# Expert selection two steps ahead, a ring of 22 expert weights, and their first loads issued earlier

**Trace summary.** One profiled execution on the slowest core, in us unless ns is written; L12 is line 12 of the kernel. 1 busy time (PEld: TensorE's weight loads), 2 busy tenths in 40 slices (PEclk: granted clock), 3 DMA queues, 4 the chain that ended last, 5 costly groups with the idle time before them and its releaser, 6 DMA issues.

```text
span 2206.6 us, 36692 instructions
## 1 busy us (share of the span) xinstructions
PE 2012.3 (91%) x14311; PEld 1620.0 (73%) x14315; DVE 937.9 (43%) x1869; ACT 744.4 (34%) x1188; POOL 698.1 (32%) x558
## 2 busy tenths in 40 slices
PE   7989999999999999999999987759999999879866
PEld 6779899998889999987768763324678687734424
DVE  5562436606633456327744341112267553512212
ACT  5554443345645443422323122112223221222212
POOL 6556648885656568810012000000000020000000
PEclk9999999999999999999989988879999999899988
DMA  7335335553444355553300369998423102697793
GB/s 227 103 109 172 115 128 182 179 188 109 134 135 153 115 165 183 169 174 115 115 39 1 129 269 418 421 420 305 162 92 138 39 1 115 259 390 312 293 420 165
DMA packets 196269, 405.95 MB, mean 184 GB/s; under 512 B 18515, under 2 KB 143846, under 8 KB 171286
## 3 DMA queue, kind: packets, MB, share of 16 engines
q1 hardware_dynamic: 192374, 390.20, 48.2%
q0 software_dynamic: 3744, 13.63, 1.6%
HBM read 400.53 MB, written 3.28 MB: 183 GB/s over the span
## 4 chain that ended last, share of the span: by engine, by line
PE 73%; DVE 7%; DMA 7%; ACT 4%; SPq 3%; issue 2%; DVEq 2%; ACTq 1%; POOL 0%; POOLq 0%
PE ps L1009 10%; PE ps L1010 9%; PE ps L1011 9%; PE ps L1340 9%; PE ps L1694 6%; DMA weight_ring<-in_w 5%; SPq L919 3%; PE ps L1605 3%; PE ps L1716 3%; DMA last_pair<-in_w 1%; PE ps L1083 1%; PE ps L1544 1%; DVEq L2231 1%; PE ps L1554 1%; PE ps L1724 1%
## 5 line engine op out<-in xcount | busy, mean ns | idle before, releaser
L2188 POOL TENSOR_TENSOR weight_ring<-weight_ring 128x512 fp32r<-128x512 f32 (+1 forms) x466 | 629.6, 1384 | 316.7 <-ACT weight_ring L1790 297.1
L1009 PE MATMUL ps<-weight_ring 128*128 128x256 f32 x1824 | 531.9, 292 | 19.0 <-DVE acts L2305 8.4
L1011 PE MATMUL ps<-weight_ring 128*128 128x256 f32 x1568 | 442.3, 282 | 0.0
L1010 PE MATMUL ps<-acts,weight_ring 128*128 128x256 f32 x1472 | 418.3, 284 | 0.0
L1009 PEld LDWEIGHTS ps<-weight_ring 128*128 128x128 f32 x1824 | 347.9, 191 | 32.7 <-issue 27.8
L1011 PEld LDWEIGHTS ps<-weight_ring 128*128 128x128 f32 x1568 | 301.3, 192 | 0.0
L1010 PEld LDWEIGHTS ps<-acts,weight_ring 128*128 128x128 f32 x1472 | 281.6, 191 | 1.9 <-issue 1.4
L1790 ACT ACTIVATE weight_ring<-weight_ring 128x2048 fp32r<-128x2048 f32 x128 | 238.7, 1883 | 84.9 <-PE ps L1011 75.7
L1340 PE MATMUL ps<-acts,weight_ring 128*128 128x272 f32 x896 | 212.8, 396 | 2.7 <-ACTq L2138 1.4
L2210 POOL CAST row_of<-slot_token 128x1 uint32 (+1 forms) x26 | 5.0, 190 | 635.5 <-PE ps L1672 426.4
L1340 PEld LDWEIGHTS ps<-acts,weight_ring 128*128 128x128 f32 x896 | 170.5, 191 | 40.8 <-issue 2.4
(11 more groups left out here) (465 smaller groups left out, 3723.2 us busy)
## 6 DMA issues: line engine op xcount, KB each, us to landing
weight_ring<-in_w SPq DMA_DIRECT2D x120, 1024.0 KB, 23.4
weight_ring<-in_w_gate_up SPq DMA_DIRECT2D x44, 1024.0 KB, 5.1
acts<-in_w SPq DMA_DIRECT2D x40, 1024.0 KB, 25.4
weight_ring<-in_w_in SPq DMA_DIRECT2D x16, 2048.0 KB, 9.0
weight_ring<-in_x_wkv SPq DMA_DIRECT2D x16, 1024.0 KB, 5.3
weight_ring<-in_w_down SPq DMA_DIRECT2D x16, 1024.0 KB, 5.0
h_area<-in_w SPq DMA_DIRECT2D x16, 1024.0 KB
last_pair<-in_w SPq DMA_DIRECT2D x16, 1024.0 KB, 24.4
```

The lines of the kernel that those rows point to most:

```text
L1009: nc.tensor.matmul(o, wh, xh, start=start, stop=False)
L1010: nc.tensor.matmul(o, wh, xr, start=False, stop=False)
L1011: return nc.tensor.matmul(o, wr, xh, start=False, stop=stop)
L2188: nc.gpsimd.tensor_tensor(r12(w), w, r12(high[:, n % HIGH, part]).bitcast(F32), ALU.subtract).then_inc(rest_ready, 1)
```

**Timings so far.**

| what | value |
|---|---|
| median of three runs | 2215.17 us (2214.48 to 2221.32) |
| the profiled execution | 2208.44 us, its span 2206.6 us |
| TensorE matmuls busy | 2012.3 us, 91% of the span |
| VectorE / ScalarE / GpSimd busy | 937.9 / 744.4 / 698.1 us |
| read from device memory | 400.53 MB, 183 GB/s over the span |
| chain that ended last | PE 73%, DVE 7%, DMA 7%, ACT 4%, SPq 3% |

**Task.**

```python
def hier_moe(h, w_grp, b_grp, w_rtr, b_rtr, w1, w3, w2):
    ...
    grp_prob = jax.nn.softmax((t @ w_grp).astype(F32) + b_grp, axis=-1)
    g_prob, g_sel = lax.top_k(grp_prob, 1)
    exp_logits = ((t @ w_rtr).astype(F32) + b_rtr).reshape(-1, N_GROUPS, EXP_PER_GROUP)
    in_grp = jnp.take_along_axis(exp_logits, g_sel[:, :, None], axis=1)[:, 0]
    e_prob, e_sel = lax.top_k(jax.nn.softmax(in_grp, axis=-1), TOP_K_IN_GROUP)
    gate = g_prob * e_prob / jnp.sum(e_prob, -1, keepdims=True)
    ...
    hid = jax.nn.silu(jnp.einsum('td,edf->tef', t, w1)) * jnp.einsum('td,edf->tef', t, w3)
    y = jnp.einsum('tef,efd->td', hid * combine[..., None].astype(hid.dtype), w2)
    return y.reshape(bsz, seq, d)

def second_block(...):
    ...
    for l in range(DEPTH):
        proj = h @ w_in[l]
        ...
        o_dn = deltanet_group(...)
        o_sa = dsa_group(...)
        mix = jnp.concatenate([o_dn, o_sa.astype(o_dn.dtype)], axis=-1) @ w_out[l]
        h = layer_norm(DEEPNORM_ALPHA * h + mix, ln1_g[l], ln1_b[l])
        ffn = hier_moe(h, w_grp[l], b_grp[l], w_rtr[l], b_rtr[l], w1[l], w3[l], w2[l])
        h = layer_norm(DEEPNORM_ALPHA * h + ffn, ln2_g[l], ln2_b[l])
    return h[:, N_META:]
```

**Change tried.** The tokens of a step are selected two steps ahead. The slots of that selection are computed between the two halves of the down products, not between the two halves of the additions, and VectorE copies them out between its two halves. Ahead of the loop two selections are made, not three, the first rows are turned before the second selection, and the first step numbers of the groups come from one product with a triangle and a sum, not from eight additions in turn. The ring has 22 places, the two new ones in an area that held nothing else; 18 loads are issued before h is turned back to rows, 12 in the kernel before, each behind the last reader of what it overwrites. The scratch for dynamic DMA is set to 2048. In the first block and the mixer, some orders change too: two memory tiles and one square root earlier, and two output tiles computed together as their heads arrive. The hunks on the order of the memory tiles are cut.

```diff
@@ -138,7 +138,7 @@
 
 
         XW = 2048
-        XS = 20
+        XS = 22
         RING_W = SLOTS * SLOT_W
         ring = two_views("weight_ring", [P, SLOTS, SLOT_W])
         acts = two_views("acts", [P, 4 * KT * S2])
@@ -151,8 +151,8 @@
         ones = sb("ones", [P, P])
         eps6 = sb("eps6", [P, 1])
         gains = sb("gains", [P, 113 + 2 * 81])
-        std = sb("std", [P, S2])
-        rstd = sb("rstd", [P, S2])
+        spare = sb("spare", [P, 4096])
+        std, rstd = spare[:, 4096 - 2 * S2:4096 - S2], spare[:, 4096 - S2:4096]
         yT = sb("yT", [P, KT, S2])
         first = ExitStack()
         memn = sb("memn", [P, KT, S1], stack=first)
@@ -283,13 +283,14 @@
         score_area = score[:, :, :].rearrange("p n t -> p (n t)")
         e_pair, tok_iota = score_area[:, 0:2 * DE], score_area[:, 2 * DE:2 * DE + 9 * 32]
         e_silu, e_hid = e_pair[:, 0:DE], e_pair[:, DE:2 * DE]
+        up_to = e_out[:, 0:64].rearrange("p (g h) -> p g h", g=8)
         started = e_pair[:, 0:MAX_STEPS * 8].rearrange("p (s g) -> p s g", g=8)
         e_rest = z_gate[:, :, :].rearrange("p h t -> p (h t)")[:, 0:DM]
 
         e_hidT = acts[:, 16 * XW - RING_W:16 * XW - RING_W + 2 * P].rearrange("p (f c) -> p f c", f=2)
         second.close()
 
-        X_PLACE = (4, 5, 6, 7, 8, 9, 10, 11, 0, 1, 2, 3, 12, 13, 14, 15)
+        X_PLACE = {s: x for s, x in zip((0, 1, 2, 3, 4, 5, 6, 7, 8, 9, 10, 11, 18, 19, 14, 15), (4, 5, 6, 7, 8, 9, 10, 11, 0, 1, 2, 3, 12, 13, 14, 15))}
 
         def expert_slot(g, m):
...
@@ -301,10 +302,13 @@
 
         def expert_weights(g, m, n=1):
 
-            if expert_slot(g, m) >= 18:
-                at = (expert_slot(g, m) - 18) * XW
+            if expert_slot(g, m) >= 20:
+                at = (expert_slot(g, m) - 20) * XW
+                return spare[:, at:at + n * XW]
+            if expert_slot(g, m) in (12, 13):
+                at = (expert_slot(g, m) - 12) * XW
                 return last_pair[:, at:at + n * XW]
-            if expert_slot(g, m) >= 16:
+            if expert_slot(g, m) in (16, 17):
                 at = DM + (expert_slot(g, m) - 16) * XW
                 return h_area[:, at:at + n * XW]
             at = X_PLACE[expert_slot(g, m)] * XW
...
@@ -729,7 +733,7 @@
 
         def up_use(s, l, nth):
 
-            return s * 3 + (3 * l + 3 + nth)
+            return s * 3 + (2 * l + 2 + nth)
 
         def row_use(s, l, nth):
 
@@ -918,40 +922,38 @@
                             src = A["w2_2"][l, 4 * g + m - 8].rearrange("(p k) n -> p (k n)", p=P)
                         sp.dma_start(expert_weights(g, m), src).then_inc(expert_in[pair_of(g, m)], 16)
 
-                    for g in range(8):
-                        for m in ((0, 1, 4, 5, 6, 7, 2, 3, 8, 9, 10, 11) if g == 0 else range(12)):
+                    for tile, places in ((("sv", l, 2), ((0, 0), (0, 1), (1, 8))),
+                                         (("od", l, 2), ((0, 4), (0, 5), (0, 6), (0, 7), (1, 6))),
+                                         (("aO", l, 2), ((0, 2), (0, 3))),
+                                         (("wo", l, 7), ((0, 8), (0, 9), (0, 10), (0, 11), (1, 7))),
+                                         (("mu", l, 0), ((1, 5),)), (("va", l, 0), ((1, 2),)), (("rt", l), ((1, 1),))):
+                        b, u = tiles[tile]
+                        sp.wait_ge(full[b], u)
+                        for g, m in places:
+                            expert_load(g, m)
+                    b, u = tiles[("ht", l, 2, 1)]
+                    sp.wait_ge(full[b], u)
+                    sp.wait_ge(htok_ready, 6 * (l + 1))
+                    for n, (t0, L) in enumerate(TOK):
+                        sp.dma_start(h_rows[t0:t0 + L, :], h_tok[0:L, n, :]).then_inc(rows_out, 16)
+                    sp.wait_ge(comb_ready, l + 1)
+                    expert_load(1, 3)
+                    expert_load(1, 9)
+                    sp.wait_ge(rows_out, 48 * (l + 1))
+                    expert_load(1, 4)
+                    b, u = tiles[("rk", l)]
+                    sp.wait_ge(full[b], u)
+                    expert_load(1, 0)
+                    for g in range(1, 8):
+                        for m in range(10 if g == 1 else 0, 12):
                             g0, m0 = divmod(12 * g + m - XS, 12)
-                            if g == 0 and m == 0:
-                                b, u = tiles[("sv", l, 2)]
-                                sp.wait_ge(full[b], u)
-                            elif g == 0 and m == 4:
-                                b, u = tiles[("od", l, 2)]
-                                sp.wait_ge(full[b], u)
-                            elif g == 0 and m == 2:
-                                b, u = tiles[("aO", l, 2)]
-                                sp.wait_ge(full[b], u)
-                            elif g == 0 and m == 8:
-                                b, u = tiles[("wo", l, 7)]
-                                sp.wait_ge(full[b], u)
-                            elif g == 1 and m == 0:
-                                b, u = tiles[("ht", l, 2, 1)]
-                                sp.wait_ge(full[b], u)
-                                sp.wait_ge(htok_ready, 6 * (l + 1))
-                                for n, (t0, L) in enumerate(TOK):
-                                    sp.dma_start(h_rows[t0:t0 + L, :], h_tok[0:L, n, :]).then_inc(rows_out, 16)
-                                sp.wait_ge(comb_ready, l + 1)
-                            elif g == 1 and m == 4:
-                                sp.wait_ge(rows_out, 48 * (l + 1))
-                            elif g == 1 and m == 6:
-                                b, u = tiles[("rk", l)]
-                                sp.wait_ge(full[b], u)
-                            elif g0 >= 0 and (m0 == 0 or (g0, m0) == (0, 0)):
+                            if m0 == 0:
                                 if g0 == 0:
                                     sp.wait_ge(steps_ready, l + 1)
 
                                 last = sp.value_load(steps[0:1, l, g0 + 10:g0 + 11], min_val=0, max_val=1000)
                                 sp.wait_ge(loop_full[UP], up_use(last, l, 1))
-                            elif g0 >= 0 and m0 == 8:
+                            elif m0 == 8:
                                 end = sp.value_load(steps[0:1, l, g0 + 1:g0 + 2], min_val=1, max_val=1000)
                                 sp.wait_ge(loop_full[ROWS[1]], row_use(end, l, 0))
                             expert_load(g, m)
...
@@ -1264,12 +1266,20 @@
                         if what == "V" and m % per == 0:
                             pe.wait_ge(v_ready, 8 * l + m // per + 1)
                         attention(l, kind, what, m)
-                if kind == "B":
-                    pe.wait_ge(sub_done, 4)
-                else:
+                if kind == "A":
                     pe.wait_ge(o_ready, 8)
                 for g in range(4):
-                    project(("o", l, g), o_src)
+                    if kind == "A" or g > 1:
+                        project(("o", l, g), o_src)
+                    elif g == 0:
+                        scaled = set()
+
+                        def o_scaled(k):
+                            if k % 2 == 0 and k not in scaled:
+                                scaled.add(k)
+                                pe.wait_ge(sub_done, k // 2 + 1)
+                            return o_src(k)
+                        project_together([("o", l, 0), ("o", l, 1)], o_scaled)
                     if g:
                         sum_branch(n0 + 1, 12 * l, g - 1)
...
@@ -1672,15 +1682,14 @@
                         last = nc.tensor.transpose(ps[:, b, k * P:(k + 1) * P], x_rows[:, (4 * a + k) * P:(4 * a + k + 1) * P], ident)
                     last.then_inc(loop_full[b], 1)
 
-                for n in range(3):
-                    if n:
-                        hold_clock(begin_l(ROWS[0], row_use(start, l, -1)), 14 if n == 1 else 3)
-                    pe.wait_ge(sel_ready, start + (3 * l + 1 + n))
-                    slots(start + n, up_use(start, l, n - 3))
-                hold_clock(begin_l(ROWS[0], row_use(start, l, -1)), 3)
+                pe.wait_ge(sel_ready, start + (2 * l + 1))
+                slots(start, up_use(start, l, -2))
+                hold_clock(begin_l(ROWS[0], row_use(start, l, -1)), 10)
                 pe.wait_ge(rows_in, start * 16 + 16 * (l + 1))
                 for a in range(2):
                     turn_rows(a, row_use(start, l, -1))
+                pe.wait_ge(sel_ready, start + (2 * l + 2))
+                slots(start + 1, up_use(start, l, -1))
                 pe.wait_ge(steps_ready, l + 1)
 
                 def expert_step(s, g):
@@ -1716,6 +1725,9 @@
                                 last = nc.tensor.matmul(ps[32 * j:32 * j + 32, b, :], e_hidT[:, f, 32 * j:32 * j + 32],
                                                         expert_weights(g, 8 + j)[:, at:at + 512], start=(f == 0), stop=(f == 1))
```

(50 more changed lines are left out.)

**Effect.** Change in run time: -1.1%.

The changed kernel takes 2192.36 us in the median of four runs (2188.84 to 2199.14) against 2215.35 us: the ratio is 0.9894, with a 95% interval from 0.9865 to 0.9924. It is faster by 23 us; 2188 was forecast, with a range from 2172 to 2206. The two profiled executions differ less, 2190.1 us of span against 2206.6, because that of before (2208.44 us) was quicker than the four runs timed here; what follows on places and mechanisms is read from the traces, and so sums to 16.5 us. The 6.5 us between 23 and 16.5 are in no trace.

What follows compares the result with a forecast made beforehand. The prediction took the kernel to be bound by expert weights where the change acts. Its terms, 12 + 15 + 3 + 1 - 4 = 27 us gained, gave 2188 us, with a range from 2172 to 2206.

Steps and rivals of the forecast that it cites:

- TensorE waits for weights in the loops, at the full rate of the DMA engines: Both expert loops: TensorE's longest waits are for loads not landed, 32.2 and 33.5 us in three each, DMA at 420 GB/s.
- Six loads issued earlier save 15 us of streaming in each loop: Ahead of each expert loop: 18 loads issued before h is turned, not 12, at 2.5 us each; 15 us less to stream.
- In the second loop, a first wait shorter by 10 us and two loads more held while a group of many steps fills the ring, 5 us: Second expert loop: some 10 us off the first wait, 5 us from two loads more held across the stall; 15 us gained.
- The first loop gains 12 us: First expert loop: the stream hardly pauses until its last loads, so about 12 us of the 15 are gained.
- One slow start fewer in each loop, 3 us: Both loops: up products after a wait take 8.51 us, not 7.05; one wait gone in each gains 3 us.
- The new selection costs 4 us, because the gather comes late: Expert steps: the gather follows the same step's slots, some 4 us later; 4 us in all taken off the gain.
- The first rows turned at once, and the start, 1 us: Ahead of the loops: earlier row turning and the shorter sum fall mostly into the first wait; 1 us with the start.

**Why the prediction was right in its time and wrong in its sum.**

The main cause of the gain: the ring holds two loads more, so the stream of weights stands 5 us further ahead each time that it stops because the ring is full; one such stop in the first expert loop and two in the second have a wait for weights behind them. With the ring put back to 20 places and all else of the change left in, the kernel took 2205.9 us, not 2192.4, and the two loops 481.7 us, not 465.4. The rest is ahead of the loops: the orders of the first block alone, put into the kernel before, brought it from 2213.7 to 2203.5 us (median; 0.36% by the ratio) with no change in the loops. The kernel with 20 places gained the same 0.36%, so beside these orders no gain is shown without the two places. The setting of the DMA scratch was not changed alone; the median time from a gather's issue to its landing was 8.9 us before and 8.6 with it.

- **TensorE waits for weights in the loops, at the full rate of the DMA engines: right.** The waits fell from 44.7 to 39.2 us and from 45.8 to 32.3 us, and the rate in the waits stayed at 420 GB/s. The Trainium skill, HBM Reference, Specifications (TRN2), gives about 425 GB/s for a core that streams alone; the traces agree, with 420 to 424.
- **Six loads issued earlier save 15 us of streaming in each loop: wrong, and the largest miss.** I took it that the stream would go on without a pause. It can't: with 22 loads in, the ring is full before the first step starts, and the stream ran at 51 GB/s in the 11 us that hold the first up products (48 in the second loop), where the kernel before ran at 400 and 307. The earlier loads left idle a time that the later ones could have used. With 22 places and the loads issued as late as before, the loops were 2.5 and 2.7 us longer, and the time 2200.6 us.
- **In the second loop, a first wait shorter by 10 us and two loads more held while a group of many steps fills the ring, 5 us: the second part right, the first off.** The first wait fell from 10.1 to 2.7 us, but the first step got longer, 20.4 us and not 16.7, so step 3 starts only 3.5 us sooner behind step 1. The gain is 5 us for each stop with a wait behind it, and there are two: without the two places the second loop is 10.7 us longer. In all the loop gained 7.1 us, as the selection took some back; with the old selection (three steps ahead, slots between the additions) it is 1.9 us shorter still.
- **The first loop gains 12 us: it gained 1.9.** One stop of 5 us, less 1.4 us of slower first up products and 1.8 us of longer steps behind the last wait.
- **One slow start fewer in each loop, 3 us: wrong.** The waits got shorter, but as many remain: step 12 of the second loop starts behind a wait still, and its up products take 9.9 us, 8.55 before. Slow starts came on top ahead of the loops: TensorE now has nothing to do while the first gather lands, and the first up products take 8.5 us in the first loop and 9.9 in the second, 7.1 before. Over the 11 us that hold them the mean granted clock is 0.73 and 0.69, and 1.00 in the kernel before. The granted clock is either 1.2 or 2.4 GHz; these are mixtures. The Trainium skill, TensorE: Matmul & The Clock Gate, HAM oscillation — how this bites in real kernels, tells of this pattern, products that start slow behind each wait for a DMA; the trace agrees with these numbers. With the old selection put back, where TensorE is kept busy with products until its rows are there, the first up products took 7.1 us.
- **The new selection costs 4 us, because the gather comes late: the size right, the cause wrong.** With the old selection put back the two loops were 5 us shorter in the traces, while the time, 2191.0 us, is not told apart from 2192.4. No step inside the loops waits for a gather. Part of the 5 us are the slow first up products just named. The rest is in the steps: the late ones are longer, 17.0 to 17.6 us against 16.7, and with the old selection they are 16.71 again. That the slots are the cause is read from the trace and not tried: they take 0.85 us between the down halves, so the second half of the results comes out later, while the additions that the slots used to separate now wait for it. VectorE has that half ready at 1526.16 us (1525.47 + 0.69), and the second additions start at 1526.29. Before, it was ready at 1532.77, and the slots kept TensorE until 1533.63. At the first step of a group (17.5 us), 0.5 us in which TensorE waits for nothing that the profile shows stand ahead of the up products; before, they were not there.
- **The first rows turned at once, and the start, 1 us: wrong twice.** The orders of the first block were taken for nothing much; they are a lead of 7 to 9 us at 680 us in all five kernels that have them, 4 to 6 us of it at the two output tiles. Before, TensorE waited 2.3 us there for four head pairs and had a mean granted clock of 0.86 around them; now it has no wait, and a clock of 0.91 in the changed kernel and of 1.00 in the one with the orders alone. The first rows turned at once are no gain that shows: with the old order the first step came 1.2 us sooner behind the mixer's last output tile in the first loop and 2.2 us later in the second.

So 27 us were forecast and 23 measured, but the total is near by luck. The loops were overrated: 26 us with the gather's cost taken off, 8.9 in the traces. The parts around them were overlooked: 1 us, and 7.6 in the traces. The two misses cancel in part, to 16.5 us. The other 6.5 us of the 23 come of the kernel before, whose profiled execution was that much quicker than its median, and stay open.

**What to carry to other kernels.**

Loads issued earlier are worth only as much as there are places that stay free for the stream: read the DMA rate while the consumer takes its first bite, and if it falls to a few tens of GB/s, count places and stops, not loads. Here a place was worth about its load time, 2.5 us, once for every stop that a wait for loads follows. A piece of work that has slack in one spot of a tight loop (here 0.73 us of slots that TensorE did while another engine finished) need not be free in another.

**What was not expected of the hardware.**

The half-clock stretches outside the loops do not repeat from kernel to kernel where the compute engines run the same code. The lead over the kernel before fell from 7.2 us at 1200 us to 5.0 at 1220 in the changed kernel, whose granted clock was 0.94 from 1190 to 1217 us, and stayed at 9.05 in the kernel that has only the orders of the first block, with a clock of 1.00 there; that one lost 3.8 us between 1780 and 1880 us, at a clock of 0.93 from 1771 to 1876, where the changed kernel had 0.98 and lost nothing. So a few us of difference between two traces, outside the stretch that was changed, are no evidence.
